# The last head pair of a stick-breaking layer with its values' strip last, and six places for split weights

## The chip, the cores and the metric

The program runs on the 8 cores of one Trainium2 chip. Each core computes 128 of the 1024 tokens and exchanges nothing with the others. The metric is the device time of the slowest core in microseconds (us), lower is better.

## The reference, cut to what matters

Two layers, each a token mixer and a SwiGLU feed-forward part, both behind an RMS norm and added to the residual. Layer 0 mixes by sparse attention. Layer 1, with which this case deals, is stick-breaking attention with 16 heads of 64 features:

```python
def _stick_breaking_mixer(h, w_in, w_out):          # layer 1
    q, k, v = split(h @ w_in, 3)                    # 16 heads of 64
    z = einsum('bhqd,bhkd->bhqk', q * HEAD_DIM ** -0.5, k)
    log_1m_beta = where(before, -softplus(z), 0.0)
    suffix = reversed_cumsum(log_1m_beta) - log_1m_beta
    a = where(before, exp(-softplus(-z) + suffix), 0.0)
    return einsum('bhqk,bhkd->bqhd', a, v) @ w_out

h = h + mix
h = h + (silu(y @ w1) * (y @ w3)) @ w2              # y = rmsnorm(h), D_FF = 2816
out = rmsnorm(h)
```

## The kernel before, in words

All inputs are float32. To multiply at that precision on TensorE, both factors are split into a high part (ScalarE casts it to fp32r) and a low part (VectorE subtracts), and each product is three matmuls: high by high, high by low, low by high. A weight tile thus passes SP (load), ScalarE (high part), VectorE (low part), TensorE.

The function `recent_stick_and_tail` holds layer 1 from its projections to the output. It works only on the last 320 positions (a token's stick has run out before that, which the kernel tests at its end); where it has not, a branch that computes all positions follows, which the runs here do not take.

**First half, the heads.** The 16 heads go in 8 pairs j = 0 to 7 (`PAIRS`). A pair needs three strips of `w_in`, 1024 x 128 each: keys (`which` 0), values (1), queries (2). `strip(j, which)` multiplies one on TensorE, line 144: 24 matmuls of 320 columns for keys and values, 24 of 128 columns for queries. Strips are loaded, split and multiplied in the order of `strip_index`, in two places of SBUF. TensorE does per pair:
- `scores(j, h)` (lines 3910, 3911): the scores of one head, two matmuls. It waits for the low parts of keys and queries.
- ScalarE's `sigmoids` makes keep and beta, GpSimd cuts both by the causal edge, and VectorE's `weights(j, h)` scans keep to a running product (3743), multiplies it into beta (3749) and notes its end (3750).
- `turn(j, which)` (3926) transposes the values (0) or the weights of a head (1, 2); VectorE's `keep_turned` copies the result out of PSUM (3733).
- `products(j, h)` (3938): weights by values; VectorE's `drain` takes the result of both heads to `own_mix`, whose high and low parts follow (`mix_high_part`, `mix_low_part`, 3764).

The loop is software-pipelined: pass j multiplies the strips of pair j + 1. What is left of the last pair follows the loop.

**Second half, the tail.** 74 pieces of weights, 128 x 1024 (512 KB) each, in the order of `TAIL`: pieces 0 to 7 are the out projection (piece k needs the mixed features of pair k), then six blocks of the feed-forward part, in general 8 pieces "up" and 4 pieces "down". A piece is loaded into one of `PREFETCHED` = 19 ring places, `piece_high` (ScalarE, 3591) and `piece_low` (VectorE, 3771) split it into one of `SPLITS` = 4 places, and `piece_products` (TensorE, 3965) multiplies it in 6 matmuls of 512 columns and counts `taken`. ScalarE may write a place again when `taken` says that the piece four before is done. Two of the four places lie in the buffers of the strips, so pieces 2 and 3 wait for the last strip. SP loads piece i + 19 when the low part of piece i is done. Behind piece 6, `add_h` (3976) adds the residual into the same PSUM banks; behind piece 7, `keep_h` (VectorE) copies h out in two halves, `turn_h` transposes it, the gain is applied, and high and low parts (`y_high_part`, `y_low_part`) are the input of the feed-forward part. The scale of the norm (`squares_of`, `first_half_mean`, `root`, `inverse_root`) is needed only when the first block's gate is computed.

Every engine works off its own queue in the written order. An instruction that waits holds up all behind it.

## Time and profile before

| | us |
|---|---|
| time before, median of 3 runs | 1052.37 |
| the 3 runs | 1059.09, 1052.37, 1051.3 |
| the profiled execution, in all | 1057.17 |
| its span on the slowest core (7) | 1055.1 |
| spans of cores 0 to 7 | 1046.3, 1049.1, 1048.6, 1042.7, 1050.7, 1042.9, 1052.9, 1055.1 |
| mean granted clock of cores 0 to 7 | 0.952, 0.951, 0.952, 0.957, 0.951, 0.959, 0.935, 0.936 |
| busy on core 7: TensorE, VectorE, ScalarE, GpSimd | 942.7, 659.7, 546.6, 183.0 |

The profile shows one execution; its numbers belong to 1057.17 us, not to the median. Times in its rows count from the start of the span. On core 7 the function above runs from about 776 us to the end, its second half from about 899 us. The granted clock is given as a share of 2.4 GHz. "issue" in a chain of waits is time in which the profile shows nothing that the engine waited for.

### The profile page before, as it was taken

The page shows a single profiled execution, that of the slowest core. Times are in us where ns is not written, and L with a number is a line of the kernel's source. Part 1 is how long each engine was busy: PE and PEld are TensorE (multiplying, and loading weights), DVE is VectorE, ACT ScalarE, POOL GpSimd, SP SyncE. Part 2 cuts the span into 40 slices and gives each one's busy share as a digit, 9 for nine tenths or more (in the row PEclk, how much of TensorE's full clock was granted, in tenths as well). Part 3 has the DMA queues.
Part 4 walks back from the last instruction along what each step waited for, and adds up shares of the span by engine and source line. Part 5 has one row for each costly group of instructions (what it writes and reads, how often), then busy time and mean ns, then how long its engine had stood idle before and what let it go on. Part 6 is the DMA issues. An engine that isn't in the chain of part 4 may idle for free. (4 is left out here: it accounts for less than half of the span.)

```text
span 1055.1 us, 15192 instructions; the slowest of 8 cores (1042.7 to 1055.1 us)
## 1 busy us (share of the span) xinstructions
PE 942.7 (89%) x5736; PEld 855.3 (81%) x5736; DVE 659.7 (63%) x1013; ACT 546.6 (52%) x920; POOL 183.0 (17%) x215
## 2 busy tenths in 40 slices
PE   4999999958889898986689999999968999689996
PEld 3878888958788797976689999999968889468885
DVE  5653622666979898874354545444555777478775
ACT  7343421546787877764444333333455555267664
POOL 4400000054765757420000000000000000000000
PEclk9999999967999999998889999999988999698887
DMA  8212231310000000003234444443425875269960
GB/s 240 49 60 92 68 108 40 111 26 2 1 8 2 8 2 1 2 1 120 80 100 160 141 149 151 147 154 140 136 85 156 226 233 165 77 191 307 319 223 22
DMA packets 40428, 113.44 MB, mean 108 GB/s; under 512 B 5652, under 2 KB 6200, under 8 KB 40352
## 3 DMA queue, kind: packets, MB, share of 16 engines
q1 hardware_dynamic: 39280, 110.74, 33.2%
q0 software_dynamic: 1072, 1.69, 0.6%
q8 instruction: 47, 0.77, 0.3%
q14 instruction: 29, 0.24, 0.1%
HBM read 111.89 MB, written 0.52 MB: 107 GB/s over the span
## 5 line engine op out<-in xcount | busy, mean ns | idle before, releaser
L144 PE MATMUL PS<-XH,WHI 128*128 128x320 f32 (+3 forms) x872 | 278.9, 338 | 45.5 <-DVE WLO L331 30.0
L144 PE MATMUL PS<-XL,WHI 128*128 128x320 f32 (+3 forms) x872 | 273.7, 332 | 0.0
L144 PE MATMUL PS<-XH,WLO 128*128 128x320 f32 (+3 forms) x872 | 273.3, 331 | 0.0
L326 ACT CAST WHI<-W 128x1024 fp32r<-128x1024 f32 (+1 forms) x129 | 132.7, 1029 | 178.8 <-PE PS L144 149.4
L144 PEld LDWEIGHTS PS<-XH,WHI 128*128 128x128 f32 (+1 forms) x872 | 167.8, 193 | 60.0 <-issue 22.5
L331 DVE TENSOR_TENSOR WLO<-W,WHI 128x1024 fp32r<-128x1024 f32 (+1 forms) x129 | 156.6, 1214 | 95.4 <-ACT WHI L326 94.9
L144 PEld LDWEIGHTS PS<-XL,WHI 128*128 128x128 f32 (+1 forms) x872 | 168.6, 193 | 8.9
L144 PEld LDWEIGHTS PS<-XH,WLO 128*128 128x128 f32 (+1 forms) x872 | 168.4, 193 | 8.9
L2399 ACT CAST rppr<-PS 128x384 fp32r<-128x384 f32 (+2 forms) x160 | 74.7, 485 | 36.3 <-PE PS L2755 34.2
L2622 DVE TENSOR_TENSOR rppr<-PS,rppr 128x384 fp32r<-128x384 f32 (+2 forms) x160 | 84.4, 557 | 13.8 <-ACT rppr L2399 13.0
L2610 DVE TENSOR_REDUCE rnmr<-PS 128x1 f32<-128x640 f32 (+3 forms) x80 | 76.7, 959 | 11.3 <-PE PS L2744 10.4
L3684 POOL TENSOR_SCALAR_AFFINE_SELECT lkeepr<-lkeepr 128x128 f32<-128x128 f32 x16 | 4.7, 293 | 430.5 <-ACT lkeepr L3570 430.5
L2755 PE MATMUL PS<-ident,rtr 128*128 128x128 f32 x388 | 66.6, 283 | 10.8 <-DVE rppr L2622 8.0
L2388 ACT ACTIVATE rtr<-PS,rnmr 128x640 f32<-128x640 f32 (+3 forms) x64 | 58.3, 910 | 18.3 <-DVE rnmr L2610 17.6
L2452 POOL TENSOR_SCALAR rtr<-rtr,rrecr,gates 128x640 f32<-128x640 f32 (+2 forms) x52 | 52.0, 1000 | 64.1 <-DVE rrecr L2615 54.7
L2755 PEld LDWEIGHTS PS<-ident,rtr 128*128 128x128 f32 x388 | 44.0, 144 | 17.0 <-DVE rppr L2622 13.3
L144 PE MATMUL PS<-mhfr,WHI 128*128 128x320 f32 x176 | 54.6, 310 | 0.2 <-DVE WLO L331 0.2
L144 PE MATMUL PS<-mhfr,WLO 128*128 128x320 f32 x176 | 54.4, 309 | 0.0
L144 PE MATMUL PS<-mlfr,WHI 128*128 128x320 f32 x176 | 54.4, 309 | 0.0
L2026 DVE TENSOR_TENSOR proj<-PS,frstdr 128x1024 f32<-128x1024 f32 x12 | 14.6, 1224 | 61.2 <-PE PS L144 57.6
L2816 PE MATMUL PS<-rppr,rvsr 128*128 128x256 f32 x288 | 51.8, 303 | 0.7 <-DVE rppr L2622 0.7
L2737 PE MATMUL PS<-rkar,rqr 128*128 128x384 f32 (+2 forms) x160 | 46.8, 376 | 6.3 <-DMA rqr<-qext 3.6
(288 smaller groups left out, 1721.5 us busy)
## 6 DMA issues: line engine op xcount, KB each, us to landing
W<-w SPq DMA_DIRECT2D x60, 512.0 KB, 3.3
lstridedr<-tail_w SPq DMA_DIRECT2D x48, 512.0 KB, 9.0
lflatr<-tail_w SPq DMA_DIRECT2D x26, 512.0 KB, 11.6
W<-sb_in SPq DMA_DIRECT2D x24, 512.0 KB, 4.3
W<-nsa_in SPq DMA_DIRECT2D x20, 512.0 KB, 3.8
H<-x SPq DMA_DIRECT2D x8, 512.0 KB, 12.3
W<-cmp_strips SPq DMA_DIRECT2D x8, 512.0 KB, 3.6
W<-nsa_out SPq DMA_DIRECT2D x8, 512.0 KB, 3.9
```

The costliest lines, as they stand in the source:

```text
L144: last = nc.tensor.matmul(out[:, span.psum(part)], w[:, k, :], x[:, k, part], start=(k == 0 and w is whi and x is xh), stop=(k == n - 1 an ...
L326: self.nc.scalar.copy(self.m.WHI[:, slot, 0:n, 0:cols], self.m.W32[:, slot, 0:n, 0:cols]).then_inc(self.high, 1)
L331: self.nc.vector.tensor_tensor(self.m.WLO[:, slot, 0:n, 0:cols], self.m.W32[:, slot, 0:n, 0:cols], self.m.WHI[:, slot, 0:n, 0:cols].bitcas ...
L2026: nc.vector.tensor_tensor(m.proj[:, job[1], :], psum, rstd[:], ALU.mult).then_inc(st.drained, 1)
L2388: nc.scalar.activation(buf.probs(v)[:, 0:n], score_psum(v), ACT.Exp, bias=buf.nm[:, slot:slot + 1], accum_out=buf.sum[:, slot:slot + 1]).t ...
L2399: nc.scalar.copy(buf.pp[:, p % 2, 0, t0 - a:t1 - a, (v % 2) * P:(v % 2) * P + P], turn_psum(("unit", v, k))[:, 0:(t1 - t0) * P].rearrange( ...
L2452: nc.gpsimd.tensor_scalar(t, t, buf.rec[:, slot:slot + 1], gate, ALU.mult, ALU.mult).then_inc(scaled, 1)
L2610: nc.vector.tensor_reduce(buf.nm[:, slot:slot + 1], score_psum(v), AX.X, ALU.max, negate=True).then_inc(maxed, 1)
L2622: nc.vector.tensor_tensor(buf.pp[:, p % 2, 1, t0 - a:t1 - a, cols], turn_psum(("unit", v, k))[:, 0:(t1 - t0) * P].rearrange("p (t n) -> p ...
L2737: nc.tensor.matmul(out[:, c0:c1], first, buf.ka[:, b, a * P + c0:a * P + c1], start=True, stop=False)
L2755: last = nc.tensor.transpose(turn_psum(key)[:, (t - t0) * P:(t - t0 + 1) * P], buf.probs(v)[:, (t - a) * P:(t - a + 1) * P], m.ident[:])
L2816: last = nc.tensor.matmul(out, lhs, rhs, start=start, stop=(closes and n == len(todo) - 1))
```

## The change

- `strip_index` maps through a new `position`: for the last pair the order of the strips is keys, queries, values. On TensorE the last pair's scores stand ahead of its values' strip, and its turns, formerly spread among the pieces, stand together. ScalarE and VectorE are written in the matching order.
- There are six places for split pieces (`SLOTS`), the last two in the strips' buffers. Pieces 0 to 3 are split in passes 3 to 6 of the loop, one per pass.
- The ring of loaded pieces has 15 places, not 19, and SP starts loading pieces at strip 2, not 5.
- `piece_products` takes `halves`: pieces 4 to 7 go over the first 512 output columns, then over the second; `keep_h(0)` waits only for the first. The residual is added ahead of piece 4. The last piece of the kernel keeps its order.
- Squares and root of the norm stand behind the first splits of the feed-forward part.
- SP no longer waits for the output inside the block, but behind the branch.

```diff
@@ -3379,11 +3379,10 @@
...
-PREFETCHED = 19
-OUT_WHEN = ((0, 1), (2,), (3,), (4,), (5,), (6,))
...
+PREFETCHED = 15
...
-    splits_at = [m.big + 8 * t, m.big + 10 * t, m.st, m.st + 2 * t]
+    splits_at = [m.big + 8 * t, m.big + 10 * t, m.big + 12 * t, m.big + 14 * t, m.st, m.st + 2 * t]
+    SLOTS = len(splits_at)
...
-    flat = m.at(f"lflat{tag}", m.big + 12 * t, [P, 7, 2, HALF])
-    ring = [strided[:, 2 * i:2 * i + 2, 0:HALF] for i in range(12)] + [flat[:, i] for i in range(7)]
+    flat = m.at(f"lflat{tag}", m.big + 16 * t, [P, 3, 2, HALF])
+    ring = [strided[:, 2 * i:2 * i + 2, 0:HALF] for i in range(12)] + [flat[:, i] for i in range(3)]
@@ -3481,13 +3481,14 @@
...
     def strip_index(j, which):
-        return 3 * j + which
...
+        return 3 * j + position(j, which)
+
+    def position(j, which):
+
+        return (0, 2, 1)[which] if j == PAIRS - 1 else which
+
+    def source(j, at_position):
+        return strip_of(w_in, (1, 2, 0)[position(j, at_position)] * PAIRS + j)
@@ -3505,8 +3506,8 @@
...
-                if s >= 3 * PAIRS - PREFETCHED:
-                    piece(s - 3 * PAIRS + PREFETCHED)
+                if 2 <= s < 2 + PREFETCHED:
+                    piece(s - 2)
@@ -3517,12 +3518,11 @@
             for half in range(2):
                 sp.wait_ge(scaled, half + 1)
                 sp.dma_start(out[:, half * HALF:(half + 1) * HALF], y_tok[:, half, :]).then_inc(stored, 16)
-            sp.wait_ge(stored, 32)
...
             def piece_high(i):
...
-                if i in (2, 3):
+                if i == SLOTS - 2:
                     act.wait_ge(st.low, 3 * PAIRS + 2)
-                if i == 3:
+                if i == SLOTS - 1:
                     act.wait_ge(st.multiplied, 3 * PAIRS + 2)
-                if i >= SPLITS:
-
-                    act.wait_ge(taken, i - SPLITS + 1)
-                nc.scalar.copy(whi[i % SPLITS][:], ring[i % PREFETCHED]).then_inc(high, 1)
+                if i >= SLOTS:
+
+                    act.wait_ge(taken, i - SLOTS + 1)
+                nc.scalar.copy(whi[i % SLOTS][:], ring[i % PREFETCHED]).then_inc(high, 1)
@@ -3633,38 +3633,48 @@
...
-            for j in range(PAIRS):
+            for j in range(PAIRS - 1):
+                last_pair = j == PAIRS - 2
...
-                values_kept(j + 1)
+                if last_pair:
+                    queries_high(j + 1)
+                else:
+                    values_kept(j + 1)
                 sigmoids(j, 1)
                 split(j + 2, 0)
                 if j >= 2:
                     mix_high_part(j - 2)
-                if j == PAIRS - 2:
...
+                if j >= 3:
+                    piece_high(j - 3)
+            j = PAIRS - 1
+            sigmoids(j, 0)
+            sigmoids(j, 1)
+            mix_high_part(j - 2)
+            values_kept(j)
             piece_high(4)
             piece_high(5)
-            mix_high_part(PAIRS - 1)
-            for i in range(6, last_out + 4):
-                piece_high(i)
+            mix_high_part(j - 1)
+            piece_high(6)
+            mix_high_part(j)
+            piece_high(7)
             root_table()
-            for k in range(2):
-                act.wait_ge(h_kept, k + 1)
-                squares_of(0, k, h[:, k, :])
-                if k == 0:
-                    first_half_mean(0)
-                y_high_part(k)
+            piece_high(8)
+            piece_high(9)
+            y_high_part(0)
+            y_high_part(1)
+            piece_high(10)
+            squares_of(0, 0, h[:, 0, :])
+            first_half_mean(0)
+            piece_high(11)
+            squares_of(0, 1, h[:, 1, :])
             root(0)
+            piece_high(12)
             tasks = tasks_of(gate, keep_hidden)
-            for i in range(last_out + 4, len(TAIL)):
+            for i in range(13, len(TAIL)):
                 piece_high(i)
                 for task in tasks.get(i, ()):
                     task()
...
             def keep_h(k):
-                dve.wait_ge(taken, last_out + 1)
+                if k == 0:
+                    dve.wait_ge(half_out, 1)
+                else:
+                    dve.wait_ge(taken, last_out + 1)
                 nc.vector.tensor_copy(h[:, k, :], acc[:, k, :]).then_inc(h_kept, 1)
@@ -3817,7 +3830,8 @@
...
-            for j in range(PAIRS):
+            for j in range(PAIRS - 1):
+                last_pair = j == PAIRS - 2
...
                 keep_turned(j, 1)
+                if last_pair:
+                    queries_low(j + 1)
                 weights(j, 1)
                 split(j + 2, 0)
                 if j >= 2:
                     mix_low_part(j - 2)
-                if j == PAIRS - 1:
-                    piece_low(2)
+                if last_pair:
+                    weights(j + 1, 0)
+                    weights(j + 1, 1)
                 keep_turned(j, 2)
-                if j == PAIRS - 2:
-                    piece_low(0)
-                    piece_low(1)
-            piece_low(3)
-            mix_low_part(PAIRS - 2)
+                if j >= 3:
+                    piece_low(j - 3)
+            j = PAIRS - 1
+            drain(j - 1)
+            mix_low_part(j - 2)
+            for which in range(3):
+                keep_turned(j, which)
             piece_low(4)
-            drain(PAIRS - 1)
+            mix_low_part(j - 1)
+            drain(j)
             piece_low(5)
-            mix_low_part(PAIRS - 1)
-            for i in range(6, last_out + 3):
+            mix_low_part(j)
+            for i in range(6, 10):
                 piece_low(i)
-            for k in range(2):
-                keep_h(k)
-            for k in range(2):
...
+            keep_h(0)
+            keep_h(1)
+            y_kept_part(0)
+            y_kept_part(1)
             for k in range(2):
                 y_low_part(k)
+            for i in range(10, 13):
+                piece_low(i)
             inverse_root(0)
...
-            for i in range(last_out + 3, len(TAIL)):
+            for i in range(13, len(TAIL)):
@@ -4003,43 +4007,42 @@
...
             for j in range(PAIRS - 1):
+                last_pair = j == PAIRS - 2
                 strip(j + 1, 0)
...
-                strip(j + 1, 1)
+                strip(j + 1, 2 if last_pair else 1)
...
-                strip(j + 1, 2)
-                products(j, 0)
+                if last_pair:
+                    products(j, 0)
+                    scores(j + 1, 0)
+                    scores(j + 1, 1)
+                    strip(j + 1, 1)
+                else:
+                    strip(j + 1, 2)
+                    products(j, 0)
                 turn(j, 2)
             j = PAIRS - 1
-            scores(j, 0)
-            turn(j, 0)
-            scores(j, 1)
             products(j - 1, 1)
-
...
-            for i in OUT_WHEN[0]:
...
+            for which in range(3):
+                turn(j, which)
+            for i in range(2):
+                piece_products(i).then_inc(taken, 1)
             products(j, 0)
-            for i in OUT_WHEN[3]:
-                piece_products(i)
+            piece_products(2).then_inc(taken, 1)
             products(j, 1)
-            for i in OUT_WHEN[4]:
-                piece_products(i)
-            for i in OUT_WHEN[5]:
-                piece_products(i)
+            piece_products(3).then_inc(taken, 1)
             add_h()
-            piece_products(last_out)
+            for half in range(2):
+                for i in range(4, last_out + 1):
+                    last = piece_products(i, (half,))
+                    if half:
+                        last.then_inc(taken, 1)
+                if not half:
+                    last.then_inc(half_out, 1)
@@ -4064,7 +4067,11 @@
...
-                piece_products(i)
+                if i == len(TAIL) - 1:
+                    for half in range(2):
+                        piece_products(i, (half,)).then_inc(finished, 1)
+                else:
+                    piece_products(i).then_inc(taken, 1)
@@ -4132,15 +4139,20 @@
...
     stick_left = nc.values_load(m.flag[0:1, 0:1])
     with nc.If(stick_left):
+        nc.sync.wait_ge(stored, 32)
...
     nc.end_ifs()
+
+    nc.sync.wait_ge(stored, 32)
```

**TensorE, from the last strip to the first pieces.** L144 is a strip, L3938 (now L3949) the value product, L3926 (L3937) a turn, L3910 and L3911 (L3921, L3922) a head's scores, L3965 (L3972) a piece. Before:

```order
L144 MATMUL PS<-XH,WLO 128x128
L3938 MATMUL PS<-latr,lvtokr 64x128 x3
L3926 MATMUL PS<-ident,lbetar 128x128 x3
L3910 MATMUL PS<-lk1r,lq1r 128x320
L3911 MATMUL PS<-lklor,lq1r 128x320
L3926 MATMUL PS<-ident,lvfeatr 128x128 x3
L3910 MATMUL PS<-lk1r,lq1r 128x320
L3911 MATMUL PS<-lklor,lq1r 128x320
L3938 MATMUL PS<-latr,lvtokr 64x128 x3
L3965 MATMUL PS<-lwhi0r,lmixhir 128x512 x2
L3965 MATMUL PS<-lwlo0r,lmixhir 128x512 x2
L3965 MATMUL PS<-lwhi0r,lmixlor 128x512 x2
```

Now, ahead of the last strip:

```order
L3921 MATMUL PS<-lk1r,lq1r 128x320
L3922 MATMUL PS<-lklor,lq1r 128x320
L3937 MATMUL PS<-ident,lbetar 128x128 x3
L3949 MATMUL PS<-latr,lvtokr 64x128 x3
L3921 MATMUL PS<-lk1r,lq1r 128x320
L3922 MATMUL PS<-lklor,lq1r 128x320
L3921 MATMUL PS<-lk1r,lq1r 128x320
L3922 MATMUL PS<-lklor,lq1r 128x320
L144 MATMUL PS<-XH,WHI 128x320
```

and behind it:

```order
L144 MATMUL PS<-XH,WLO 128x320
L3937 MATMUL PS<-ident,lbetar 128x128 x3
L3949 MATMUL PS<-latr,lvtokr 64x128 x3
L3937 MATMUL PS<-ident,lvfeatr 128x128 x3
L3937 MATMUL PS<-ident,lbetar 128x128 x6
L3972 MATMUL PS<-lwhi0r,lmixhir 128x512 x2
L3972 MATMUL PS<-lwlo0r,lmixhir 128x512 x2
L3972 MATMUL PS<-lwhi0r,lmixlor 128x512 x2
L3972 MATMUL PS<-lwhi1r,lmixhir 128x512 x2
L3972 MATMUL PS<-lwlo1r,lmixhir 128x512 x2
```

The four matmuls of the last pair's scores moved ahead of the last strip, which is now one of 320 columns, and the three turns stand in front of piece 0.

**VectorE, the last pair.** `lklor` is the keys' low part, `lq1r` the queries', WLO that of a strip, `lprodr` the scan, `lbetar` the weights, `latr` the copy of turned weights. Before:

```order
L331 TENSOR_TENSOR WLO<-W_52,WHI 128x1024
L3733 COPY latr<-PS 128x384
L3743 SCALAR_TENSOR_TENSOR lprodr<-lkeepr 128x320
L3749 TENSOR_TENSOR lbetar<-lbetar,lprodr 128x320
L3750 TENSOR_SCALAR lendsr<-lprodr 128x1
L3764 TENSOR_TENSOR lmixlor<-own_mix,lmixhir 128x128
L3733 COPY latr<-PS 128x384
L3771 TENSOR_TENSOR lwlo0r<-lstridedr,lwhi0r 128x1024
L3771 TENSOR_TENSOR lwlo1r<-lstridedr,lwhi1r 128x1024
L3718 SCALAR_TENSOR_TENSOR lq1r<-PS,lq1r 64x128 x2
L3758 COPY own_mix<-PS 64x128 x2
```

Now, from the queries' low part on:

```order
L3728 SCALAR_TENSOR_TENSOR lq1r<-PS,lq1r 64x128 x2
L3753 SCALAR_TENSOR_TENSOR lprodr<-lkeepr 128x320
L3759 TENSOR_TENSOR lbetar<-lbetar,lprodr 128x320
L3760 TENSOR_SCALAR lendsr<-lprodr 128x1
L3774 TENSOR_TENSOR lmixlor<-own_mix,lmixhir 128x128
L3753 SCALAR_TENSOR_TENSOR lprodr<-lkeepr 128x320
L3759 TENSOR_TENSOR lbetar<-lbetar,lprodr 128x320
L3760 TENSOR_SCALAR lendsr<-lprodr 128x1
L3753 SCALAR_TENSOR_TENSOR lprodr<-lkeepr 128x320
L3759 TENSOR_TENSOR lbetar<-lbetar,lprodr 128x320
L3760 TENSOR_SCALAR lendsr<-lprodr 128x1
L3743 COPY latr<-PS 128x384
```

The weights of both heads of the last pair now stand ahead of the copy that follows them, and no piece split stands ahead of the queries.

**TensorE, the end of the out projection.** L3976 adds the residual, L3982 (now L3986) turns h. Before:

```order
L3965 MATMUL PS<-lwhi2r,lmixhir 128x512 x2
L3965 MATMUL PS<-lwlo2r,lmixhir 128x512 x2
L3965 MATMUL PS<-lwhi2r,lmixlor 128x512 x2
L3976 MATMUL PS<-ident,H 128x128 x8
L3965 MATMUL PS<-lwhi3r,lmixhir 128x512 x2
L3965 MATMUL PS<-lwlo3r,lmixhir 128x512 x2
L3965 MATMUL PS<-lwhi3r,lmixlor 128x512 x2
L4046 MATMUL PS<-lendsr,ones 128x16
L3982 MATMUL PS<-ident,lstridedr 128x128 x8
```

Now, where the first half ends and the second begins:

```order
L3972 MATMUL PS<-lwhi0r,lmixhir 128x512
L3972 MATMUL PS<-lwlo0r,lmixhir 128x512
L3972 MATMUL PS<-lwhi0r,lmixlor 128x512
L3972 MATMUL PS<-lwhi1r,lmixhir 128x512
L3972 MATMUL PS<-lwlo1r,lmixhir 128x512
L3972 MATMUL PS<-lwhi1r,lmixlor 128x512
L3972 MATMUL PS<-lwhi4r,lmixhir 128x512
L3972 MATMUL PS<-lwlo4r,lmixhir 128x512
L3972 MATMUL PS<-lwhi4r,lmixlor 128x512
```

Before, each row is a pair of matmuls, one for either half of the output columns; now each is one matmul, pieces 6 and 7 (places 0 and 1) of the first half and then piece 4 (place 4) of the second.

## Rows read from the trace of the kernel before

**Rows 1.** Cores of the profiled execution: span and mean granted clock.

```profile
core 4: 1050.7 us, clock 0.951
```

**Rows 2.** Chain of waits, core 7: start us, us, what.

```profile
884.83 3.52 PE PS L144 x24
...
889.15 0.34 PE PS L3910
...
894.79 2.73 PE PS L144 x24
897.53 0.80 PE PS L3938 x6
898.33 0.48 PE PS L3926 x3
898.80 3.58 issue
...
925.52 0.81 PE PS L3938 x6
...
933.10 1.39 PE PS L3965 x6
...
934.51 0.70 DVE lstridedr L3777
...
938.14 16.43 PE PS L3965 x66
...
1044.74 0.73 ACT lstridedr L3597 x2
...
1045.50 0.29 ACT lstatsr L3602
```

**Rows 3.** Timeline of TensorE, core 7: start, us, line, operation, idle before.

```profile
914.52 1.22 PE L3965 MATMUL PS<-lwhi2r,lmixhir 128*128 128x512 f32 x2 [3.31 <-DVE lwlo2r L3771]
...
928.27 0.73 PE L3965 MATMUL PS<-lwhi1r,lmixhir 128*128 128x512 f32 x2 [1.95 <-DVE lwlo1r L3771]
```

**Rows 4.** Stretches of core 7: length, busy (x) by engine, clock, DMA share, GB/s.

```profile
902.40:926.30 23.90, 18.81 (x61) 13.32 (x61) 8.72 (x16) 5.90 (x10) 1.12 (x4) 0.64 0.32 109
...
938.10:1044.00 105.90, 105.86 (x440) 87.72 (x441) 84.22 (x81) 72.63 (x80) 0.00 (x0) 0.83 0.73 233
```

**Rows 5.** The feed-forward part of core 4, in the same columns.

```profile
941.60:1040.00 98.40, 96.48 (x442) 76.77 (x442) 84.32 (x82) 72.63 (x80) 0.00 (x0) 1.00 0.75 246
```

**Rows 6.** Core 3, the stretch that answers to the first of rows 4.

```profile
901.50:922.20 20.70, 15.59 (x61) 11.14 (x61) 8.71 (x16) 5.90 (x10) 1.12 (x4) 0.84 0.35 117
```

**Rows 7.** Timeline of VectorE, core 7, in the columns of rows 3.

```profile
889.19 0.60 DVE L3758 COPY own_mix<-PS 64x128 f32<-64x128 f32 x2 [1.88 <-PE PS L3938]
...
893.29 1.23 DVE L331 TENSOR_TENSOR WLO<-W,WHI 128x1024 fp32r<-128x1024 f32 x1
894.83 0.56 DVE L3733 COPY latr<-PS 128x384 f32<-128x384 f32 x1 [0.32 <-PE PS L3926]
...
896.29 0.49 DVE L3749 TENSOR_TENSOR lbetar<-lbetar,lprodr 128x320 f32<-128x320 f32 x1
...
901.69 0.59 DVE L3718 SCALAR_TENSOR_TENSOR lq1r<-PS,lq1r 64x128 fp32r<-64x128 f32 x2
```

**Rows 8.** Timeline of ScalarE, core 7, in the same columns.

```profile
894.69 0.43 ACT L3574 ACTIVATE lbetar<-PS 128x320 f32<-128x320 f32 x1
```

**Rows 9.** Timeline of TensorE, core 0, within the feed-forward part.

```profile
981.63 0.74 PE L3965 MATMUL PS<-lwhi2r,lstridedrr 128*128 128x512 f32 x2 [0.26 <-DVE lwlo2r L3771]
```

**Rows 10.** Waits of SP's queue, core 7: us in total, times, longest.

```profile
SPq L3499 <- DMA out<-lstridedr: 1.7, 1, 1.7
```

**Rows 11.** SP's issues of the output, core 7: start, us for both.

```profile
1047.81 1.01 SPq L3519 DMA_DIRECT2D out<-lstridedr  x2
```

**Rows 12.** Piece loads of core 0 issued from 1000 to 1010 us.

```profile
DMA to landing us min/median/max: 13.2/13.8/14.4
```

**Rows 13.** Stretch of core 0, in the columns of rows 4.

```profile
990.00:1000.00 10.00, 9.74 (x43) 7.75 (x42) 8.47 (x8) 7.47 (x8) 0.00 (x0) 1.00 0.98 288
```

87 lines of the change are left out of this document (27 added, 60 removed).

## Prediction

> **What bounds the kernel now.** I read the spans of the cores first, then the chain of waits, then the timelines of TensorE, VectorE and ScalarE where the chain leaves TensorE. Core 7 is the slowest of the profiled execution (span 1055.1 us, table of the profile); 2.07 us lie around its span (1057.17 in all). That execution is 4.8 us above the median of 1052.37. The reason stands in the feed-forward part: core 7 needs 105.9 us for it at a granted clock of 0.83 [rows 4], core 4 some 98.4 us at 1.00 [rows 5]. Core 4's span of 1050.7 us [rows 1] plus 2.07 is 1052.8, so core 4 is what the median looks like. I follow core 7, whose chain of waits is the one that sets the end.
>
> The chain shows TensorE fully busy until 898.80 us and from 938.14 us on; in between it leaves the engine again and again [rows 2]. I take two marks: the start of the last pair's key strip (884.83) and the end of the last value product (926.34, from the row at 925.52). **From mark to mark it is 41.5 us.** Idle in it: 3.58 us before the last pair's scores [rows 2] and, between 902.4 and 926.3, 23.9 less 18.8 = 5.1 us [rows 4], the longest of these 3.31 us before piece 2 [rows 3]: together 8.7. The rest of the loss is the clock. From 902.4 to 926.3 TensorE is busy 18.8 us at a mean clock of 0.64 [rows 4]; 18.8 x 0.64 = 12.0 us is the work at full clock, so half clock (1.2 GHz) costs 6.8 us. On core 3 the same work takes 15.6 us busy at 0.84 [rows 6], 3.6 us above those 12.0.
>
> Why TensorE idles there: the queries' low parts run on VectorE at 901.69, behind the splits of pieces 0 and 1 [rows 7], and the last pair's weights can only follow.
>
> **The last pair, step by step.** Durations are those of [rows 2, 7, 8]: a long strip 3.52, the query strip 2.73, a product 0.80, a head's scores two matmuls of 0.34 (one less in the shadow behind a strip: 0.48), a turn 0.48, a piece 1.39. TensorE up to 890.31 is unchanged: strip, product, scores, turn. Then:
> - query strip 2.73, second scores 0.48, turn 0.48: 894.00. VectorE is then still in the split of the value strip (893.29 + 1.23) and copies the turned tile for 0.56: 895.1. **Idle 1.1.**
> - product 0.80, the last pair's scores 1.36 (queries' low parts are done at 895.7, in front of them), value strip 3.52, turn 0.48: 901.3.
> - The next product needs the copy of that turn. VectorE queues this copy behind both weights of the last pair. The second of these multiplies a sigmoid that ScalarE may write only when the same turn has read the buffer. So the path is sigmoid 0.43, multiply 0.49, copy 0.56, and by my estimate 0.6 for the cut on GpSimd, the end flag and the hand-overs: 903.35. **Idle 2.1.**
> - product 0.80, two turns 0.96: 905.1. The third turn needs the copy of the first, which is queued behind the drain (0.60) and a small low part: some 0.7 later, 905.8. **Idle 0.7**, turn 0.48: 906.3.
> - pieces 0 and 1 (1.39 each), product, piece 2, product: 2.78 + 0.80 + 1.39 + 0.80: **912.1.**
>
> Their splits are long done (0 to 3 lie in the loop's iterations) and cost nothing. There VectorE has 1.88 us idle ahead of its drain [rows 7], and a split is as long as a strip's, 1.23. If that cover were gone, a regular pair would grow by up to 1.2 us four times. From mark to mark it is now 27.3 us at full clock, against 41.5: **14.2 us less.**
>
> **The clock in it.** Three waits remain, of 1.1, 2.1 and 0.7 us. No row shows this pattern. Bounds: 0 if no fall, 6.8 as before [rows 4]. The nearest row is core 3, where half clock cost 3.6 us [rows 6], behind idle time longer than any that is left here; core 7 went through 1.95 us of idle time at 928.27 and kept full clock (its two matmuls take 0.73 us, and 1.22 at 914.52) [rows 3]. The slowest of eight cores counts, so I take 2.5 us, nearer to core 3 than to nothing.
>
> **Out projection by halves, and the norm.** Before, from 926.34 to 938.14: 11.8 us [rows 2], with three pieces (5, 6, 7) left and 1.95 us idle in it [rows 3]. Now five are left (3 to 7), 2 x 1.39 = 2.8 us more; the idle time goes, since pieces 3 and 4 cover the drain and VectorE has the low part of piece 7 some 4.5 us behind the mark, where it is wanted at 5.2; and the first copy of h (0.70) lies beside the second half of the columns. 2.8 - 1.95 - 0.7: **0.1 us more.** The halves only pay for the move.
>
> **The start of the feed-forward part.** Squares and the small step behind each (0.73 + 0.29 us twice, taken from the same steps at the kernel's end [rows 2]) stood ahead of the first splits, partly in idle time; now they lie between the splits of pieces 10, 11 and 12. By durations (1.0 and 1.2 us for a split's two parts), the low parts of 11, 12 and 13 are ready 4.2, 6.05 and 7.75 us behind the start, where TensorE wants them at 4.2, 5.6 and 7.45: **0.9 us lost.**
>
> **Six places in the steady state: 0.** On cores at full clock TensorE waits 0.26 us for the low part at 981.63 [rows 9], once in each block of 12 pieces. That wait follows from ScalarE's order: the gate of a block waits for the block's last piece and the next split stands behind it in the queue. A fifth and sixth place don't let it pass. At clock 0.83 there is no wait at all. The last piece by halves has the order that it had.
>
> **Output wait behind the branch.** SP waits 1.7 us for the output [rows 10], and every engine's read of the flag is behind it. The issues end at 1048.8 [rows 11], the wait thus at 1050.5, and the span 4.6 us later, so the transfer is covered: **1.7 us less**, down to 0 if something else ends later.
>
> **Earlier loads, shorter ring.** The first pieces are loaded beside strips 2 to 4, whose splits had slack of some microseconds: 0. The ring has 15 places, not 19. In the steady state a piece is wanted each 1.49 us (98.4 / 66 [rows 5]), so a load leads by about 22 us less two pieces, 19 us, where it was 25. Loads took up to 14.4 us to land [rows 12]: 0.
>
> The demand is 524 KB in 1.49 us, 352 GB/s; core 0 got 288 GB/s in one stretch [rows 13], so the ring does run down. The Trainium skill (HBM Reference, Specifications (TRN2)) gives a core some 358 GB/s when its pair streams too. By that figure the ring would just hold; by the row it loses ground, slowly. The term stays 0 by both.
>
> **Sum.** 14.2 - 2.5 - 0.1 - 0.9 + 1.7 = 12.4 us. The profiled execution would go from 1057.17 to 1044.8, the median from 1052.37 to **1040.0 us** (1.2% faster).
>
> **Rivals.**
> - *The clock falls as often as before.* The waits of 1.1, 2.1 and 0.7 us lie within 12 us, and between the second and the third TensorE has only small work. Against it: the longest waits of before, 3.58 and 3.31 us, are gone. The full 6.8 us would be paid, 4.3 more than forecast: 1044.3.
> - *The slowest core runs at 0.83 in the feed-forward part.* Core 7 did so in the profiled execution [rows 4], core 6 has the same mean clock in the table, and one of three runs took 1059.09. The tail is then 105.9 us, not 98.4: 1040.0 + 7.5 = 1047.5. For it: a denser out projection brings all cores into this part with less slack. Against: two of three runs show no such time. The Trainium skill (TensorE: Matmul & The Clock Gate, Part 1) says that a peak-current limit takes a whole die to 13/16 once three of its cores run dense matmuls. Here core 7 was at 0.83 and core 4 of the same die at 1.00 [rows 4, 5], so the trace does not follow it; if it held, the 7.5 us would fall on every run.
> - *The move does less than drawn.* VectorE carries both weights of the last pair, and if its hand-overs are slower the idle times come to the 6.9 us of before (3.58 + 3.31) and not 3.9: 3 us back, 1043.0.
> - *Slower: the loads become the bound.* With a ring of 15, 49 of 74 pieces are still to be issued when the feed-forward part starts. TensorE needs 98.4 us for it. To eat the gain, the 49 would have to take 98.4 + 12.4 us, 2.26 us each, that is 232 GB/s. The lowest rate shown under load is 288 [rows 13]. It would first show when a load takes over 19 us. From 232 GB/s on the kernel is slower than 1052, at 220 GB/s by some 6 us: 1058.
>
> **Chances.** Forecast 0.68 (1036.3 to 1042); clock as before 0.12; 0.83 on the slowest core 0.12; the move does less 0.04; loads 0.04. A change under 1% (10.5 us, a time above 1041.8) can hardly be told from none. So faster 0.68, within 1% 0.28, slower 0.04. The range takes in no fall at all (1037.5) and waits shorter by 1.2 us (1036.3), and above the clock case with 1.5 us of other waits (1045.8); outside lie the 0.83 case, the loads and a little of the forecast.
>
> **What would show it.** Right: the last pair's scores ahead of the last strip; TensorE's idle time from key strip to last value product about 4 us, the longest some 2 us in front of the product that follows the last strip; from mark to mark 27 to 31 us; short waits for pieces 11 to 13; one wait of 0.26 us per block as before; no wait of ScalarE for a piece's load; the end 4.6 us behind the output's issue. Wrong: a wait over 3 us, a regular pair over 14 us, loads landing after 19 us.

## The result, and the profile after

The changed kernel takes **1039.74 us** (median of 5 runs, lowest 1038.87), the kernel before on the same chip 1052.95 (median of 5). The ratio is 0.9864 with an interval from 0.9822 to 0.9906: 1.4% faster, and the interval reaches just under 1%. Forecast were 1040.0 us and a gain of more than 1%. Two of the five executions took 1100 us with one die at a lower granted clock, as some of the kernel before do; ratios and the medians below leave them out.

The profiled execution took 1038.87 us. Its slowest core is core 0:

```profile
core 0: 1037.2 us, clock 0.955
...
core 7: 1033.3 us, clock 0.959
```

The spans run from 1031.9 to 1037.2 us, and no core is near the 0.83 that core 7 had in the feed-forward part before [rows 4]. First TensorE around the last pair, core 0 (timeline: start, us, line, operation, idle before):

```profile
896.49 1.19 PE L3949 MATMUL PS<-latr,lvtokr 128*64 128x128 f32 x6 [1.20 <-DVE latr L3743]
897.61 0.63 PE L3921 MATMUL PS<-lk1r,lq1r 128*128 128x320 f32 x1
...
907.94 0.87 PE L3949 MATMUL PS<-latr,lvtokr 128*64 128x128 f32 x6 [2.23 <-DVE latr L3743]
...
910.46 0.52 PE L3937 MATMUL PS<-ident,lbetar 128*128 128x128 f32 x3 [0.85 <-DVE lvtokr L3743]
...
928.63 0.73 PE L3972 MATMUL PS<-lwhi2r,lstridedrr 128*128 128x512 f32 x2 [1.38 <-DVE lstridedrr L3800]
934.76 0.70 PE L3972 MATMUL PS<-lwhi0r,lstridedrr 128*128 128x512 f32 x2 [0.33 <-DVE lwlo0r L3781]
943.68 0.72 PE L3972 MATMUL PS<-lwhi0r,lstridedrr 128*128 128x512 f32 x2 [0.26 <-DVE lwlo0r L3781]
```

Three waits stand where the prediction drew them, 1.20, 2.23 and 0.85 us, 4.28 in all; the waits of 3.58 and 3.31 us are gone [rows 2, 3], and so is a third one of before, here on its core 0:

```profile
919.01 1.22 PE L3965 MATMUL PS<-lwhi3r,lmixhir 128*128 128x512 f32 x2 [1.78 <-DVE lwlo3r L3771]
```

Behind the first wait of the changed kernel the matmuls take 0.63 us, not 0.41: half clock, on this core. On core 7 it stays at full clock. Here is the same stretch (product ahead of the last pair's scores, to the last value product) on core 0 and on core 7 (length, busy (x), clock, DMA share, GB/s):

```profile
896.50:916.90 20.40, 17.32 (x83) 0.83 0.16 51
```

```profile
895.50:912.90 17.40, 14.30 (x82) 1.00 0.18 60
```

The fall costs 3.0 us (3.6 to 3.7 on cores 1 and 3, which are still at half clock behind the second wait). Cores 0, 1, 2, 3 and 5 pay it, cores 4, 6 and 7 don't. The wait of 2.23 us is explained by VectorE, core 0:

```profile
906.74 0.49 DVE L3759 TENSOR_TENSOR lbetar<-lbetar,lprodr 128x320 f32<-128x320 f32 x1 [4.45 <-POOL lbetar L3694]
907.15 0.15 DVE L3760 TENSOR_SCALAR lendsr<-lprodr 128x1 f32<-128x1 f32 x1
907.33 0.56 DVE L3743 COPY latr<-PS 128x384 f32<-128x384 f32 x1
907.80 1.22 DVE L3781 TENSOR_TENSOR lwlo3r<-lstridedr,lwhi3r 128x1024 fp32r<-128x1024 f32 x1
```

VectorE is idle for 4.45 us, then multiplies, and only then copies the turned tile that TensorE has had ready since 905.7. The output at the end (SP's issue on core 0), where the wait of rows 10 is gone:

```profile
1030.99 1.00 SPq L3520 DMA_DIRECT2D out<-lstridedr  x2
```

The issue ends at 1031.99, the span 5.2 us later. What ends last is in the rows of the branch behind the read of the flag: before (core 7) it was TensorE's branch instruction, which ends with the span at 1055.1; now (core 0) that instruction ends at 1036.7, and the last row is SP's wait for the output, at 1037.2. Before, then now (duration in ns, start):

```profile
L4143 PEldq COMPARE_BRANCH  x1: 3569/3569/3569, 1051.6 to 1051.6; - x1
```

```profile
L4153 PEldq COMPARE_BRANCH  x1: 3369/3369/3369, 1033.3 to 1033.3; - x1
...
L4155 SPq EVENT_SEMAPHORE  x1: 17/17/17, 1037.2 to 1037.2; - x1
```

Loads of core 0 into the twelve places of the ring that lie in `lstridedr`, issued between 980 and 1010 us, land in:

```profile
DMA to landing us min/median/max: 12.4/13.7/15.7
```

Over all places and all eight cores the longest takes 16.4 us. No wait of ScalarE for a piece's load is in the trace of any core.

**How the runs are compared.** Single times hide an effect of 1 or 2 us, because the last pair starts at different times on the cores (880.8 to 888.2 us before, 880.7 to 886.9 after, means 884.5 and 884.7). So I read four lengths on each core's TensorE timeline. *Mark*: start of the last pair's key strip to the end of the last value product's row (0.2 to 0.3 us more than the chain reading of the prediction). *Out*: from there to the first feed-forward matmul. *FFN*: from there to the end of the last matmul's row (0.7 us more than to the chain's). *End*: from the end of SP's output issue to the span's end. Mark and out are best read together: of before, the mark holds pieces 0 to 4, of the changed kernel 0 to 2, so 2.8 us of work have moved from mark to out.

| kernel | idle in mark | mark, by core | out | FFN | end | time |
|---|---|---|---|---|---|---|
| before | 8.7 | 38.5 to 41.9 | 11.8 or 13.4 | 98.4 to 98.6, cores 6, 7 at 106.5 | 6.1 to 6.6 | 1052.95 |
| changed | 4.3 | 28.0 to 31.8 | 11.7 | 99.2 to 99.4 | 4.9 to 5.6 | 1039.74 |
| e1 | 8.7 | 38.5 to 41.9 | 11.8 or 13.4 | 98.4 to 98.5 | 5.0 to 5.7 | 1047.77, one run |
| e2 | 4.5 | 29.8 to 30.0 | 11.7 | 100.0 to 100.1 | 4.9 to 5.2 | 1041.95 |
| e3 | 6.4 | 34.5 to 37.0 | 11.8 or 13.4 | 98.4 to 98.6 | 6.4 to 6.7 | 1047.52, one run |
| e4 | 4.3 | 31.0 to 31.8 | 12.5 | 99.1 to 99.2 | 5.1 to 5.3 | 1056.03, one run |
| e5 | 4.3 | 31.0 to 31.8 | 13.9 to 14.4 | 99.9 to 100.1 | 5.0 to 5.5 | 1044.71, one run |
| e6 | 2.6 | 26.4 or 29.4 | 11.7 | 99.3 or 100.0 | 5.0 to 5.4 | 1043.85, one run |
| e7 | 4.3 | 28.1 to 31.8 | 11.7 | 98.4 to 98.5 | 5.0 to 5.3 | 1043.18, one run |
| e8 | 3.4 | 27.3 or 30.3 | 11.7 | 98.5 or 100.0 | 5.0 to 5.8 | 1042.07, ratio 0.9884 |
| e9 | 1.3 | 25.9 | 11.0 | 99.2 to 99.4 | 4.9 to 5.5 | 1034.88, one run |
| e10 | 4.3 | 28.0 to 31.6 | 11.7 | 100.0 to 101.9 | 4.9 to 5.6 | 1041.92, one run |
| e11 | 2.9 or 3.7 | 27.5 to 28.2 | 11.7 | 99.3 | 5.0 to 5.4 | 1040.21, one run |
| e12 | 0.65 | 23.8 | 11.7 | 98.4 to 98.6, core 6 at 100.0 | 5.1 to 5.5 | 1032.64, ratio 0.9814 |

Rows of e2 and e4 are cores 0 to 3, since cores 4 and 5 ran at a lower clock; cores 6 and 7 agree with them but for the mark of e4, which is 28.1 us there, at full clock. Two values with "or" mean that each core shows one or the other; where the idle time in the mark is 4.3, the third wait of 0.85 us is missing on cores that are still at half clock. The kernel before took at least 1050.3 us beside e1 to e4, 1053.3 beside e5 to e8 and 1051.2 beside e9 to e12.

### The profile page after: what moved, and what is told of

It is laid out like the page before. It is cut to its first block and busy times, and to the rows that moved or that the text cites. A ratio compares the mean times of both kernels' runs of the same rounds, so it can differ in the third digit from the quotient of the medians.

```text
span 1037.2 us, 15193 instructions; the slowest of 8 cores (1031.9 to 1037.2 us)
## 1 busy us (share of the span) xinstructions
PE 929.9 (90%) x5736; PEld 842.8 (81%) x5736; DVE 659.0 (64%) x1013; ACT 544.2 (52%) x920; POOL 183.6 (18%) x215
## 5 line engine op out<-in xcount | busy, mean ns | idle before, releaser
L144 PE MATMUL PS<-XH,WHI 128*128 128x320 f32 (+3 forms) x872 | 279.9, 339 | 46.2 <-DVE WLO L331 30.4
L144 PE MATMUL PS<-XL,WHI 128*128 128x320 f32 (+3 forms) x872 | 274.4, 333 | 0.0
L144 PE MATMUL PS<-XH,WLO 128*128 128x320 f32 (+3 forms) x872 | 273.9, 332 | 0.0
L144 PEld LDWEIGHTS PS<-XH,WHI 128*128 128x128 f32 (+1 forms) x872 | 168.5, 194 | 60.8 <-issue 24.2
L144 PEld LDWEIGHTS PS<-XL,WHI 128*128 128x128 f32 (+1 forms) x872 | 169.4, 194 | 8.9
L144 PEld LDWEIGHTS PS<-XH,WLO 128*128 128x128 f32 (+1 forms) x872 | 169.2, 194 | 8.8
L2755 PEld LDWEIGHTS PS<-ident,rtr 128*128 128x128 f32 x388 | 43.9, 144 | 17.1 <-DVE rppr L2622 13.4
L144 PE MATMUL PS<-mhfr,WHI 128*128 128x320 f32 x176 | 54.5, 310 | 0.2 <-DVE WLO L331 0.2
L144 PE MATMUL PS<-mhfr,WLO 128*128 128x320 f32 x176 | 54.4, 309 | 0.0
L144 PE MATMUL PS<-mlfr,WHI 128*128 128x320 f32 x176 | 54.4, 309 | 0.0
## 6 DMA issues: line engine op xcount, KB each, us to landing
H<-x SPq DMA_DIRECT2D x8, 512.0 KB, 11.8
```

Of the source, the lines that this page charges most:

```text
L144: last = nc.tensor.matmul(out[:, span.psum(part)], w[:, k, :], x[:, k, part], start=(k == 0 and w is whi and x is xh), stop=(k == n - 1 an ...
L2755: last = nc.tensor.transpose(turn_psum(key)[:, (t - t0) * P:(t - t0 + 1) * P], buf.probs(v)[:, (t - a) * P:(t - a + 1) * P], m.ident[:])
```

## The experiments

**e1: the output wait alone.** The kernel before, with the semaphore made outside the branch and the wait behind it:

```diff
-            sp.wait_ge(stored, 32)
...
     nc.end_ifs()
+    nc.sync.wait_ge(stored, 32)
```

> The kernel before, with only the wait for the output moved behind the branch. In the trace of before the span ends 6.3 us behind the end of the output's second issue (1048.82 to 1055.1), in that of the changed kernel 5.2 us (1031.99 to 1037.2): 1.1 us, where the prediction's term was 1.7. If the wait is covered whole, as predicted, the distance here is 4.6 us; if something of fixed length behind the last issue limits it, the distance is 5.2 us again, whatever stands ahead. The time is within 3 us of before, too little to be told by one look.

Measured 5.0 to 5.7 us from issue to end on the eight cores, 6.1 to 6.6 before. The slowest two cores:

```profile
core 2: 1046.0 us, clock 0.951
...
core 5: 1045.7 us, clock 0.951
```

The wait of 1.7 us is gone from SP's list and the mean over the cores falls from 6.3 to 5.3 us, 1.0 less. The rows of the branch behind the read of the flag show where the rest went (means over the eight cores, behind the issue's end). TensorE starts to read the flag at 0.47 us, not 2.23: 1.76 earlier. But the read takes 0.75 us, not 0.49, and its branch instruction still 3.50 (3.56 before). It would end the span at 4.79; SP comes to its wait behind the branch 0.50 us later, on every core:

```profile
L4147 SPq EVENT_SEMAPHORE  x1: 17/17/17, 1046.0 to 1046.0; - x1
```

That is core 2, whose span ends at 1046.0. Before, SP was past its wait 2.0 to 2.3 us behind the issue, so the transfer itself can hardly be what ends at 5.3; that it is SP's own way over the branch is not shown.

**e2: the strips in their old order**, the rest of the change kept.

```diff
-        return (0, 2, 1)[which] if j == PAIRS - 1 else which
+        return which
```

(with queries, weights, scores and value copy back behind the last strip)

> The changed kernel, but the last pair's strips in the order of the other pairs (keys, values, queries) and its scores behind the last strip. Everything else stays: six places, splits of pieces 0 to 3 in the loop, the turns together ahead of piece 0, halves. Theory 1, the order of the strips makes the gain: TensorE waits again some 3.6 us before the last pair's scores, half clock follows, and from the start of the last key strip to the end of the last value product it takes 31 us or more at full clock (27.7 in the changed kernel). Theory 2, taking the piece splits from in front of the queries' low parts and the turns from among the pieces makes the gain: by the durations of the rows the waits are 1.2 us before the scores, 0.4 and 2.6 us before the turns, 4.2 in all, as many as in the changed kernel (4.3), and mark to mark is 27 to 28 us at full clock. Time: 1043 to 1047 by theory 1, within 3 us of 1039.7 by theory 2.

The mark is 29.8 to 30.0 us on cores 0 to 3, 6 and 7, the mean over the changed kernel's eight cores 30.1. TensorE waits, core 0:

```profile
903.46 0.38 PE L3918 MATMUL PS<-lk1r,lq1r 128*128 128x320 f32 x1 [1.32 <-issue]
...
906.70 0.55 PE L3934 MATMUL PS<-ident,lbetar 128*128 128x128 f32 x3 [0.56 <-DVE lbetar L3757]
909.82 0.87 PE L3934 MATMUL PS<-ident,lbetar 128*128 128x128 f32 x3 [2.58 <-DVE lvtokr L3741]
```

1.32 + 0.56 + 2.58 is 4.46 us of idle time, against 4.28. The 3.58 us before the scores [rows 2] are down to 1.32 with the strip where it was. Theory 1 falls: **the part of the change that names it, the strip moved last, gives next to nothing from mark to mark.** The clock is not the same in both: these six cores all fall behind the wait of 2.58 us, which costs each some 1.8 us, where five of eight lose 3.0 to 3.7 in the changed kernel. The median is 2.2 us over the changed kernel's (ratio 0.9901, 0.9866 to 0.9935; the two intervals overlap); 0.8 of it is in the FFN column, on every core read, where all six fall to half clock in the first microseconds.

**e3: two splits out of the way.** The kernel before, with the low parts of pieces 0 and 1 behind the last pair's queries:

```diff
                 queries_low(j)
+                if j == PAIRS - 1:
+                    piece_low(0)
+                    piece_low(1)
```

> The kernel before, with only the low parts of pieces 0 and 1 moved on VectorE from in front of the last pair's queries to behind them. If these two splits cause the 3.58 us wait before the last pair's scores, that wait falls to 1.2 us and the end of the last value product comes 2 us or more sooner; 5 us sooner if half clock no longer follows. If the wait has another cause (the queries' high parts on ScalarE), it stays above 3 us.

The wait before the scores falls from 3.58 to 1.32 us, and the mark from 41.8 to 34.6 (core 0, both behind a fall of the clock). The waits that stay, core 0:

```profile
909.94 1.02 PE L3965 MATMUL PS<-lwhi2r,lmixhir 128*128 128x512 f32 x2 [3.31 <-DVE lwlo2r L3771]
...
915.10 0.74 PE L3965 MATMUL PS<-lwhi3r,lmixhir 128*128 128x512 f32 x2 [1.78 <-DVE lwlo3r L3771]
```

So moving two subtractions by one place in VectorE's queue gives 7.2 us of the 10.9 that the change gives on core 0 in mark and out: 2.3 of idle time and the rest in clock. The clock differs by core, so the mean is the better measure: mark and out are 53.1 us before, 48.0 here and 41.8 in the changed kernel, 5.1 of 11.4. Pieces 2 and 3 share their places with the strips' buffers, can't be split early, and are waited for.

**e4: whole pieces.** The changed kernel with pieces 4 to 7 multiplied whole.

```diff
-            for half in range(2):
-                for i in range(4, last_out + 1):
-                    last = piece_products(i, (half,))
+            for i in range(4, last_out + 1):
+                piece_products(i).then_inc(taken, 1)
```

> The changed kernel, but pieces 4 to 7 over all columns at once, and both copies of h wait for the last. The prediction has 0.7 us for the halves (the first copy beside matmuls). Then from the end of the last value product to the first matmul of the feed-forward part it is 12.4 us at full clock, 11.7 with the halves. If the halves only move work, it is 11.7 again; if whole pieces wait less for the splits, under 11.7.

Out is 12.5 us, not 11.7, on the six cores at the usual clock: the halves give 0.8, where the prediction had 0.7.

**e5: four places.** The changed kernel without the two places in the strips' buffers.

```diff
-    ..., m.big + 14 * t, m.st, m.st + 2 * t]
+    ..., m.big + 14 * t]
```

> The changed kernel with four places for split pieces instead of six, all four clear of the strips' buffers; nothing else differs. Theory 1 (the fifth and sixth place carry the out projection's last pieces and do nothing in the steady state, as the prediction has it): ScalarE may split piece 4 only when TensorE is done with piece 0, some 5 us later than now, but TensorE asks for piece 4 only behind the turned residual, so the wait there is short; from the last value product to the first matmul of the feed-forward part 11.7 to 13 us, where it is 11.7 now; the feed-forward part itself stays at 98.6 us. Theory 2 (more places also let the splits run ahead in the steady state): the feed-forward part grows by a microsecond or more over 98.6 and waits of TensorE for low parts appear beside the 0.26 us once in a block. From mark to mark neither theory expects a change: 28 us at full clock, idle 4.3 us.

Out grows by 2.1 to 2.7 us, more than expected, as one wait of TensorE ahead of the turned half of the residual, and on core 0 the matmuls behind the next one run at half clock (1.22 us for two):

```profile
930.55 1.94 PE L3980 MATMUL PS<-ident,lstridedr 128*128 128x128 f32 x8 [2.11 <-DVE lstridedr L3784]
933.87 1.22 PE L3966 MATMUL PS<-lwhi0r,lstridedrr 128*128 128x512 f32 x2 [1.38 <-DVE lstridedrr L3794]
```

FFN is 0.7 us longer. Its waits on core 0 are five of at most 0.3 us, no more than in the changed kernel, and all eight cores are at half clock in its first microseconds, so this clock is what is left. So the places five and six carry the end of the out projection and nothing in the steady state.

**e6: the copy ahead of the multiply.**

```diff
-            def weights(j, h):
+            def weights(j, h, between=None):
...
+                if between:
+                    between()
                 dve.wait_ge(scanned, i + 1)
...
-                    weights(j + 1, 1)
-                keep_turned(j, 2)
+                    weights(j + 1, 1, lambda: keep_turned(PAIRS - 2, 2))
```

(and the low part of piece 3 behind the last pair's copies)

> The changed kernel with VectorE's queue reordered in the last pair: the copy of the turned tile of the pair before (on which the value product behind the last strip waits 2.23 us) stands between the scan and the multiply of the second head's weights instead of behind them, and the low part of piece 3 stands behind the last pair's three copies. Theory 1 (that wait is the queue of VectorE: sigmoid, cut, multiply, then the copy): the wait falls from 2.23 to about 0.6 us, and the mark to mark time on a core at full clock from 28.0 to about 26.2 us. Theory 2 (TensorE is held by the multiply itself, through the turns that need it): the idle time moves to the second turn and the sum stays near 4.3 us. On the clock: if the fall seen on five of eight cores follows from the wait of 1.20 us ahead of the scores, which this edit leaves, it stays on about as many cores; if it follows from the later waits, it goes.

The wait of 2.23 us falls to 0.65, the mark by 1.65 to 26.4 at full clock. The fall behind the wait of 1.20 stays, again on five of eight cores. The single time of 1043.85 tells nothing against it: core 1, the slowest, began its last key strip at 891.9 us, cores 0, 2 and 3 at 879 to 881.

**e7: squares early.**

```diff
+            act.wait_ge(h_kept, 1)
+            squares_of(0, 0, h[:, 0, :])
+            first_half_mean(0)
             y_high_part(0)
             y_high_part(1)
             piece_high(10)
-            squares_of(0, 0, h[:, 0, :])
-            first_half_mean(0)
             piece_high(11)
+            act.wait_ge(h_kept, 2)
             squares_of(0, 1, h[:, 1, :])
```

> The changed kernel with the squares of the first half of the residual and their mean in the idle time ahead of the norm's high parts on ScalarE, and those of the second half behind the high part of piece 11, instead of between the splits of pieces 10, 11 and 12. Theory 1 (these small steps between the splits cost the 0.7 us by which the feed-forward part is longer than before): the stretch from its first matmul to the last one falls from 98.6 to about 97.9 us and the wait of 0.33 us for a low part near its start goes. Theory 2 (the 0.7 us come from elsewhere, the shorter ring or the order of loads): it stays at 98.6 us.

FFN is 98.4 to 98.5 us on all eight cores, 0.85 less and the figure of before; the wait of 0.33 us is gone. Shown.

**e8: both, and piece 0 in the wait.** Beside e6 and e7:

```diff
+            turn(j, 0)
+            piece_products(0).then_inc(taken, 1)
             products(j - 1, 1)
-            for which in range(3):
-                turn(j, which)
-            for i in range(2):
-                piece_products(i).then_inc(taken, 1)
+            turn(j, 1)
+            turn(j, 2)
+            piece_products(1).then_inc(taken, 1)
             products(j, 0)
```

> The two edits of the runs before together (copy ahead of the multiply, squares early), and piece 0 of the out projection between the first turn of the last pair and the value product that waits behind the last strip, piece 1 behind the third turn. Theory 1 (each wait is filled by what was moved there): idle time from mark to mark from 4.3 us to about 1.8 to 2.5, mark to mark about 26 us at full clock, feed-forward part 97.9 us; with the output's tail unchanged the time is 2.5 to 3.5 us under the changed kernel's, some 1036.5 us. Theory 2 (what one place gives back, the clock or the next wait takes): within 1 us of the changed kernel.

A miss. Ratio to before 0.9884 (0.9838 to 0.9930), no better than the changed kernel's 0.9864; the mark is 27.3 us, 0.9 over e6. The first turn wants the last values, and ScalarE copies them only behind the sigmoid. TensorE and ScalarE of core 0:

```profile
907.40 0.52 PE L3943 MATMUL PS<-ident,lvfeatr 128*128 128x128 f32 x3 [1.09 <-issue]
...
911.68 0.52 PE L3943 MATMUL PS<-ident,lbetar 128*128 128x128 f32 x3 [1.10 <-DVE lvtokr L3745]
```

```profile
906.88 0.43 ACT L3553 COPY lvfeatr<-PS 128x320 f32<-128x320 f32 x1
```

**e9: turns among the pieces.** The kernel of e2, with another last stretch of TensorE (lines joined):

```diff
             scores(j, 0)
+            turn(j, 0)
             scores(j, 1)
             products(j - 1, 1)
-            for which in range(3):
-                turn(j, which)
-            for i in range(2):
-                piece_products(i).then_inc(taken, 1)
-            products(j, 0)
+            piece_products(0), (1); turn(j, 1)
             piece_products(2).then_inc(taken, 1)
-            products(j, 1)
+            turn(j, 2)
             piece_products(3).then_inc(taken, 1)
+            products(j, 0); products(j, 1)
```

> The kernel with the strips in their old order (second run of the first group), and the last pair's three turns standing among pieces 0 to 3 on TensorE, as they stood in the kernel before, instead of ahead of them; the splits of pieces 0 to 3 stay in the loop's pairs and in their own places. The stretch from key strip to last value product was 41.8 us in the kernel before, 34.6 with the splits of pieces 0 and 1 behind the queries' low parts, and 29.9 with early splits and turns ahead of the pieces. Theory 1 (the early splits of pieces 0 to 3, which four places clear of the strips' buffers allow, make the step from 34.6 to 29.9): it stays at 27 to 30 us, and no wait of TensorE for a low part of pieces 0 to 3 is seen. Theory 2 (the place of the turns makes it): it goes back to 33 us or more.

Theory 1, and beyond it: the mark is 25.9 us on all eight cores with one wait left, and no core falls out of full clock.

```profile
903.24 0.38 PE L3918 MATMUL PS<-lk1r,lq1r 128*128 128x320 f32 x1 [1.32 <-issue]
...
912.06 1.52 PE L3946 MATMUL PS<-latr,lvtokr 128*64 128x128 f32 x12
```

The mark now also holds piece 3 (1.4 us), which moved ahead of it; out is shorter by 0.7. Mark and out are 36.9 us, 4.7 less than in e2, and the single time is 1034.88 us, with the strips in their **old** order. So the turns and the last value products pulled ahead of the pieces, as the change does, cost 4.7 us of what the early splits had made room for. The edit moves both, so their shares are not told apart.

**e10: a ring of 11.** `PREFETCHED = 15` becomes `PREFETCHED = 11`.

> The changed kernel with a ring of 11 loads instead of 15, nothing else. It measures how near the loads are to the bound. A load then leads by 11 x 1.49 less two pieces, some 13.4 us, and loads took 12 to 15.7 us to land with the ring of 15. Theory 1 (landing time is set by what is queued: a shorter ring has fewer loads in flight, each lands earlier, the rate stays): the feed-forward part stays within 1 us of 98.6 and landings fall to about 9 to 11 us. Theory 2 (the landing time is the memory's own): ScalarE waits for loads, TensorE's feed-forward part grows by several us, at 66 pieces and up to 2 us each behind the first ones by tens of us.

Neither theory as written. Loads land hardly sooner (median 14.2 us on core 4 against 14.3 in the changed kernel, issued from 980 to 1010 us; mean of the eight cores' medians 13.7 against 14.2), so ScalarE waits for them, all in all 10 us on core 4. The two longest groups (engine, operand, line, waited for: us, times, longest):

```profile
ACT lwhi1r L3591 <- DMA lstridedr<-tail_w: 2.3, 4, 0.9
ACT lwhi5r L3591 <- DMA lstridedr<-tail_w: 2.1, 3, 0.9
```

But TensorE loses only 0.7 to 2.6 us of FFN, not tens.

**e11: a shorter wait, for the clock.** The changed kernel with VectorE's queue as follows in the last pair:

```diff
-                split(j + 1, 2)
+                if not last_pair:
+                    split(j + 1, 2)
                 keep_turned(j, 1)
                 if last_pair:
                     queries_low(j + 1)
+                    split(j + 1, 2)
```

> The changed kernel with VectorE's low part of the last value strip behind the copy of the turned tile and the queries' low parts of the last pair, instead of ahead of them; nothing else. TensorE's wait ahead of the value product in front of the last pair's scores falls from 1.20 to about 0.65 us by either theory. It tests the clock. Theory 1 (the fall to half clock on five of eight cores begins behind this wait, and a shorter one lets them keep the clock): all or nearly all cores take 27.5 us from mark to mark. Theory 2 (the fall comes by cores and not by this wait): about half the cores still take 30 to 31 us.

The wait is 0.65 us, and no core falls behind it. TensorE of core 1:

```profile
899.89 0.87 PE L3951 MATMUL PS<-latr,lvtokr 128*64 128x128 f32 x6 [0.65 <-DVE latr L3743]
900.69 0.41 PE L3923 MATMUL PS<-lk1r,lq1r 128*128 128x320 f32 x1
...
908.39 1.54 PE L3951 MATMUL PS<-latr,lvtokr 128*64 128x128 f32 x6 [2.23 <-DVE latr L3743]
```

Seven of eight cores fall behind the later wait instead (1.54 us for the product that takes 0.87), and since only small work follows there, it costs 0.7 us, not 3. The mark is 27.5 to 28.2 on all. Theory 1 holds for this wait, but not for the stretch: only one core takes 27.5. Nor is the length of a wait the rule. In the changed kernel three cores kept the clock through 1.20 and then 2.23 us, where seven of eight fall here behind the same 2.23; and behind the wait of 1.32 us ahead of the last pair's scores none of the 22 cores of e2, e3 and e9 fell that ran at full clock before it.

**e12: pieces in the waits.** e6, e7 and e11 together, and (lines joined):

```diff
+            piece_products(0).then_inc(taken, 1)
             products(j - 1, 1)
-            for which in range(3):
-                turn(j, which)
-            for i in range(2):
-                piece_products(i).then_inc(taken, 1)
-            products(j, 0)
+            turn(j, 0); turn(j, 1); piece_products(1)
+            turn(j, 2)
             piece_products(2).then_inc(taken, 1)
+            products(j, 0)
             products(j, 1)
             piece_products(3).then_inc(taken, 1)
```

> The best version that the runs so far point to: squares early (run e7), the copy between scan and multiply (run e6), the copy and the queries' low parts ahead of the last strip's low part (as in the run before), and the pieces of the out projection in TensorE's waits: piece 0 ahead of the value product behind the last strip (not behind the first turn, which waits for the values that ScalarE writes late), piece 1 between the second and third turn, piece 2 ahead of the last two value products, piece 3 behind them. Theory 1 (waits filled): one wait of about 0.65 us is left of 4.3, mark to mark 24.5 us at full clock instead of 28.0, feed-forward part 98.4 instead of 99.3: some 4.3 us less on a core at full clock. Theory 2 (a new wait takes their place): idle time of 2 us or more, and within 1.5 us of the changed kernel.

The best version: **0.9814 of the kernel before (0.9788 to 0.9841)**, three runs at 1032.61, 1032.64 and 1034.29 us. TensorE of core 0 has one wait in the mark, 0.65 us, and every core takes 23.8 us at full clock:

```profile
895.93 0.87 PE L3957 MATMUL PS<-latr,lvtokr 128*64 128x128 f32 x6 [0.65 <-DVE latr L3745]
...
901.96 0.71 PE L3980 MATMUL PS<-lwhi0r,lmixhir 128*128 128x512 f32 x2
...
908.23 1.52 PE L3957 MATMUL PS<-latr,lvtokr 128*64 128x128 f32 x12
```

It was not timed side by side with the changed kernel; both ratios are to the kernel before, and the intervals (from 0.9822 there, to 0.9841 here) overlap a little. By the columns it is 7 us less in the mark on a core that fell, 4.2 on one that didn't, and 0.8 in FFN; against e9, 1.4 in mark and out and 0.8 in FFN.

## Why the prediction was right, and where it was not

**Size and sign** held: 1039.74 against 1040.0. Its terms, checked on core 0 of both (mark, out, FFN and what is behind the last matmul: 41.8 + 11.8 + 98.5 + 10.5 us, now 31.0 + 11.7 + 99.2 + 9.3), come to 11.4 us, not 12.4. Between core 4 of before, which the prediction took for the median, and core 0 now lie 13.5 us; the rest is where the last pair starts, at 888.2 us there and 885.9 here, while the mean over the cores stayed. The closeness of the total is in that part luck.

- *Mark to mark, 14.2 less.* Right to half a microsecond: 41.7 to 28.0 at full clock behind the waits, 13.7. The waits are 0.1, 0.1 and 0.15 over forecast, each in its place and behind the releaser named. The prediction itself named the splits ahead of the queries as the cause of the longest wait; what it left unsaid is which edit makes the gain. e3 shows that taking splits 0 and 1 from ahead of the queries does, e9 that with 2 and 3 in places of their own the two next waits go too, and e2 that the strip moved last is not needed. And e9 against e2 shows a cost of the change that the prediction did not weigh: turns and value products ahead of the pieces take 4.7 us more than among them.
- *The clock, 2.5.* The term was too small for the core that counts: a fall costs 3.0 to 3.7 us and five of eight cores have it, and the mean over the eight cores is 2.0; 2.5 lies between the two. The range had it. The nearest row was no guide: which wait makes a core fall does not follow from its length (e11).
- *Out projection, 0.1 more.* It is 0.1 less; e4 confirms the 0.7 for the halves with 0.8.
- *Squares, 0.9 lost.* 0.85 by e7. The three times listed for this term give 0.8, not 0.9.
- *Six places, 0 in the steady state.* Right by e5. That they save 2.1 to 2.7 us ahead of the feed-forward part was in no term, though the sum used pieces 4 and 5 as ready.
- *The output wait, 1.7 less.* **This step failed in size: 1.0 by e1, 1.1 in the changed kernel (means over the cores).** From issue to end 5.2 to 5.3 us stay, where I forecast 4.6. The forecast moved everything behind the wait forward as it was. Of the 1.76 us by which e1 reads the flag earlier, the longer read takes back 0.26 and SP's wait behind the branch 0.50; neither was a term.
- *Ring of 15, 0.* Right, with less room than "a lead of 19 us against 14.4": that row was 10 us of one core, landings reach 16.4 us over the eight cores, and at 11 places ScalarE waits.
- *Rivals.* The clock rival was half right: five cores fell, but for 3.0 to 3.7 us and not 6.8, and three kept the clock. The profiled cores were all near 1.00 in the feed-forward part. The move did what was drawn (4.3 us idle, not 6.9), and loads were no bound.

On the 0.83 clock: in the kernel before, core 6 has a granted clock of 0.81 in the feed-forward part, core 5 of the same die 1.00 (TensorE, 950 to 1020 us):

```profile
950.00:1020.00 70.00, 70.00 (x274) 0.81 0.95 303
```

```profile
950.00:1020.00 70.00, 68.38 (x311) 1.00 0.90 290
```

In e2 (and in e4) it is cores 4 and 5, in e2 from 800 us on; core 4, then core 6 of the same die:

```profile
800.00:900.00 100.00, 99.83 (x601) 0.79 0.51 169
...
900.00:950.00 50.00, 44.39 (x220) 0.79 0.37 116
```

```profile
800.00:900.00 100.00, 99.45 (x678) 0.98 0.58 188
```

In each of these three profiles it is two cores with neighbouring numbers. The Trainium skill (TensorE: Matmul & The Clock Gate, Part 1) describes a peak-current limit that takes a whole die to 13/16; the level agrees with the rows, the reach doesn't.
